# Another order of products' consumers in the first up-projection pair, and of feature sums and adds in the embedding gate

### What does this kernel compute?

```python
def finish_layer(x, o_a, o_b, ga, gb, p_emb, w_oa, w_ob, w_o, g_ffn, w_up, w_down, g_ple, w_ple_gate, w_ple):
    ...
    x = x + (jax.nn.sigmoid(ga) * ya + jax.nn.sigmoid(gb) * yb) @ w_o
    x = x + jnp.square(jax.nn.relu(rms_norm(x, g_ffn) @ w_up)) @ w_down
    x = x + jax.nn.sigmoid(rms_norm(x, g_ple) @ w_ple_gate) * (p_emb @ w_ple)
    return x
```

### What does the change do?

The order of the seven products on TensorE stays. The difference of weights t4 is made right behind t2. Product p3 goes to bank 2 instead of bank 6; c22 starts from p7 (copied by ScalarE ahead of p3) and takes p6, then p5 (before: it started from p5 and took p7, then p6). The third and fourth rounded sums (k = 2, 3) change places on ScalarE and VectorE. VectorE copies the feature sums behind the late low parts and the take of p6, instead of ahead of them. In the embedding gate's first unit TensorE waits for all chunks of x ahead of the first gate product and makes the feature sums behind two chunks of it instead of three; in the first two units VectorE does the three adds onto x ahead of the accounts of their squares, and ScalarE three sigmoids ahead of three squares. (In the first unit the embedding products come ahead of the gate's, and the counts waited for are named accordingly.)

```diff
@@ -2189,10 +2189,11 @@
 DOWN = ("d0", "d1", "d2", "d3")
 TOKENS = {"p1": 0, "p7": 1, "p6": 2, "p3": 3, "p5": 4, "p2": 5, "p4": 6}
 LAST = NP - 1
+LATE = (0, 1, 3, 2)
 C_NAMES = ("c11", "c12", "c21", "c22")
 QUADS = {True: ("c22", "c21", "c12", "c11"), False: ("c11", "c22", "c21", "c12")}
-COPIES = {True: ("c11", "c12", "c21", "c22"), False: ("c11", "c21", "c22")}
-TAKES = {True: ("c21+p3", "c22+p7", "c22+x", "c22f", "c21+p5", "c21f", "c12+x", "c12f", "c11+p2", "c11f"),
+COPIES = {True: ("c11", "c12", "c22", "c21"), False: ("c11", "c21", "c22")}
+TAKES = {True: ("c22+x", "c21+p3", "c22+p5", "c22f", "c21+p5", "c21f", "c12+x", "c12f", "c11+p2", "c11f"),
          False: ("c11+p2", "c11f", "c22+x", "c22f", "c21+z", "c21f", "c12f")}
 SUMS = {True: ("t3", "t1", "t2", "t4"), False: ("t1", "t2", "t3", "t4")}
 
@@ -2219,7 +2220,7 @@
 
 
     if i == 0:
-        return {"p1": 0, "p6": 0, "p4": 0, "p7": 2, "p3": 6, "p5": 4, "p2": 6}[name]
+        return {"p1": 0, "p6": 0, "p4": 0, "p7": 2, "p3": 2, "p5": 4, "p2": 6}[name]
     x = 2 * (i % 2)
     return {"p1": x, "p6": x, "p7": x, "p4": x, "p2": 2 - x, "p5": 4, "p3": 4}[name]
 
@@ -2498,12 +2499,23 @@
             round_mlp(act, g)
 
             def ple_pair(i):
-                for q in range(6):
+                def sigmoid(q):
                     act.wait_ge(g.free, i * 12 + ple.chunk + 2 * q + 1)
                     act.activation(g.sig[:, q % 2, :], g.ple_tmp[:, q % 2, :], ACT.Sigmoid).then_inc(g.sig_s, 1)
+
+                def square(q):
                     act.wait_ge(g.px_s, i * 6 + q + 1)
                     act.wait_ge(g.acc_s, i * 6 + 2 * NCH * KD + q)
                     act.activation(g.sq[:, :].unsqueeze(1), chunk_of(g.x, i, q), ACT.Square).then_inc(g.sq_s, 1)
+
+                if first(i):
+                    for q in range(3):
+                        sigmoid(q)
+                    for q in range(3):
+                        square(q)
+                for q in range(3 if first(i) else 0, 6):
+                    sigmoid(q)
+                    square(q)
             in_pairs(act, KD, ple_pair)
             take_y(g, act, 0)
 
@@ -2534,6 +2546,7 @@
     dve.tensor_tensor(g.k_sum[2][:, k, :], both[:, :], near, ALU.subtract).then_inc(g.k_sum_s, 1)
     if m == KD - 1:
         sum_weights(dve, g, 0, "t2")
+        sum_weights(dve, g, 0, "t4")
         low_of_both(dve, g, 0)
     dve.wait_ge(g.k_sum_s, 3 * m - 6)
     dve.tensor_tensor(g.k_sum[3][:, k, :], g.x[:, m, :HALF], g.k_sum[2][:, k, :], ALU.subtract).then_inc(g.k_sum_s, 1)
@@ -2541,7 +2554,7 @@
 
 def low_of_both(dve, g, k):
 
-    dve.wait_ge(g.late_hi_s, k + 1)
+    dve.wait_ge(g.late_hi_s, LATE.index(k) + 1)
     dve.tensor_tensor(g.k_lo[4][:, k, :], g.c[C_NAMES[k]][:, :], g.k_hi[4][:, k, :].bitcast(F32), ALU.subtract).then_inc(g.late_lo_dve, 1)
 
 
@@ -2977,13 +2990,13 @@
                 pe.wait_ge(g.free, st.chunk + NCH * KD)
                 pe.wait_ge(g.acc_s, NCH * KD)
                 sum_features(pe, g, g.rstd_bc, 5)
+                pe.wait_ge(g.copied_c, copies_until(0, "c22"))
                 pe.wait_ge(g.k_lo_dve, 2)
             elif name == "p5":
                 pe.wait_ge(g.stat_s, 2)
                 pe.wait_ge(g.late_lo_dve, 4)
             elif name == "p4":
-                pe.wait_ge(g.taken, takes_until(0, "c21+p3"))
-                spread_products(pe, g, 0, 3, CW, takes_until(0, "c22+p7"))
+                spread_products(pe, g, 0, 3, CW, takes_until(0, "c21+p3"))
                 pe.wait_ge(g.taken, takes_until(0, "c22+x"))
                 pe.wait_ge(g.late_lo_dve, 6)
             elif name == "p2":
@@ -2992,7 +3005,7 @@
         elif name == "p1":
             if i == 1:
                 pe.wait_ge(g.bc_got, 3)
-            pe.wait_ge(g.taken, takes_until(i - 1, "c22+p7" if i == 1 else "c11+p2"))
+            pe.wait_ge(g.taken, takes_until(i - 1, "c21+p3" if i == 1 else "c11+p2"))
         elif name == "p2":
             pe.wait_ge(g.taken, takes_until(i - 1, "c12+x" if i == 1 else "c12f"))
         elif name == "p6":
@@ -3039,7 +3052,7 @@
         return
     product = {"x": {"c12": "p4", "c22": "p6" if i == 0 else "p7"}.get(name), "z": "p3"}.get(label[4:], label[4:])
     dve.wait_ge(g.m_done, DONE[i, product])
-    dve.wait_ge(g.copied_c, copies_until(i, name))
+    dve.wait_ge(g.copied_c, copies_until(i, "c21" if (i, label) == (0, "c22+x") else name))
     dve.wait_ge(g.taken, at - 1)
     dve.tensor_tensor(halved(c), halved(c), halves_of(g, bank_of(i, product)), ALU.add).then_inc(g.taken, 1)
 
@@ -3070,17 +3083,17 @@
 
     low_of_last(dve, g, 2)
     add_square(dve, g, g.rstd_bc, NCH - 1, NCH * KD)
+    low_of_both(dve, g, 1)
     low_of_last(dve, g, 3)
-    low_of_both(dve, g, 1)
-    sum_weights(dve, g, 0, "t4")
+    low_of_both(dve, g, 3)
     low_of_both(dve, g, 2)
-    low_of_both(dve, g, 3)
-    copy_feature_sums(dve, g)
     low_late(dve, g, 6, 0, g.late_lo_dve)
     low_late(dve, g, 6, 1, g.late_lo_dve)
+    take(dve, g, 0, "c22+x")
+    copy_feature_sums(dve, g)
     make_factors(dve, g, 0)
-    for label in ("c21+p3", "c22+p7", "c22+x"):
-        take(dve, g, 0, label)
+    take(dve, g, 0, "c21+p3")
+    take(dve, g, 0, "c22+p5")
     take_factors(dve, g, 0, 3, CW)
     for label in ("c22f", "c21+p5", "c21f"):
         take(dve, g, 0, label)
@@ -3152,12 +3165,12 @@
 def copy_c(act, g, i, name):
 
 
-    product = {"c11": "p1", "c12": "p7", "c21": "p6", "c22": "p5"}[name]
+    product = {"c11": "p1", "c12": "p7", "c21": "p6", "c22": "p5" if i else "p7"}[name]
     act.wait_ge(g.m_done, DONE[i, product])
     if i:
         act.wait_ge(g.a_lo_s, quads_until(i - 1, name))
     else:
-        act.wait_ge(g.late_lo_dve, C_NAMES.index(name) + 1)
+        act.wait_ge(g.late_lo_dve, LATE.index(C_NAMES.index(name)) + 1)
     act.activation(halved(g.c[name][:, :]), halves_of(g, bank_of(i, product)), ACT.Copy).then_inc(g.copied_c, 1)
 
 
@@ -3181,13 +3194,14 @@
     high_of_sum(act, g, KD - 1, 2)
     high_entry(act, g, 0, "p6")
     copy_c(act, g, 0, "c11")
+    high_of_both(act, g, 1)
     high_of_sum(act, g, KD - 1, 3)
     high_entry(act, g, 0, "p3")
-    high_of_both(act, g, 1)
+    high_of_both(act, g, 3)
+    copy_c(act, g, 0, "c12")
+    copy_c(act, g, 0, "c22")
     high_of_both(act, g, 2)
     high_entry(act, g, 0, "p5")
-    high_of_both(act, g, 3)
-    copy_c(act, g, 0, "c12")
     high_late(act, g, 6, 0)
     high_late(act, g, 6, 1)
     copy_c(act, g, 0, "c21")
@@ -3195,7 +3209,6 @@
     high_late(act, g, 5, 0)
     high_late(act, g, 5, 1)
     high_entry(act, g, 0, "p2")
-    copy_c(act, g, 0, "c22")
     gain_first(act, g, 1, "w11")
     gain_first(act, g, 1, "w12")
     high_entry(act, g, 1, "p1")
@@ -3335,20 +3348,34 @@
 
 def take_embedding(dve, g, st, i):
 
-    for q in range(6):
+    def embed(q):
         c = q % 3
         x = chunk_of(g.x, i, q)
 
-        gate, embedding = (q, 3 + q) if first(i) and q < 3 else (2 * q, 2 * q + 1)
+        gate, embedding = (3 + q, q) if first(i) and q < 3 else (2 * q, 2 * q + 1)
         dve.wait_ge(g.full, i * 12 + st.chunk + gate + 1)
+        if q >= 2 or not first(i):
+            dve.wait_ge(g.sig_s, i * 6 + q - 1)
         dve.tensor_tensor(g.ple_tmp[:, q % 2, :], g.bank[:, 2 * c, :CH], g.rstd_bc[:, c * CH:(c + 1) * CH], ALU.mult).then_inc(g.free, 1)
         dve.wait_ge(g.full, i * 12 + st.chunk + embedding + 1)
         dve.wait_ge(g.sig_s, i * 6 + q + 1)
         dve.tensor_tensor(g.ple_hg[:, q % 2, :], g.bank[:, 2 * c + 1, :CH], g.sig[:, q % 2, :], ALU.mult).then_inc(g.free, 1)
         dve.wait_ge(g.free, i * 12 + st.chunk + 2 * q + 2)
         dve.tensor_tensor(x, x, g.ple_hg[:, q % 2:q % 2 + 1, :], ALU.add).then_inc(g.px_s, 1)
-        add_square(dve, g, g.total, c, i * 6 + st.square + q + 1)
+
+    def account(q):
+        x = chunk_of(g.x, i, q)
+        add_square(dve, g, g.total, q % 3, i * 6 + st.square + q + 1)
         dve.tensor_scalar(x, x, g.gains[:, 3, bass.ds(i * 2 + q // 3, 1)], None, ALU.mult).then_inc(g.pdone_s, 1)
+
+    if first(i):
+        for q in range(3):
+            embed(q)
+        for q in range(3):
+            account(q)
+    for q in range(3 if first(i) else 0, 6):
+        embed(q)
+        account(q)
 
 
 def add_square(dve, g, total, c, at):
@@ -3395,12 +3422,12 @@
         for c in range(NCH):
             embedding(c)
         pe.wait_ge(g.w_split, st.unit + 1)
-        for c in range(NCH):
-            if c == 2:
-                pe.wait_ge(g.x_added, ENDS_OF_CHUNKS)
-            gate(c, range(6))
+        pe.wait_ge(g.x_added, ENDS_OF_CHUNKS)
+        gate(0, range(6))
+        gate(1, range(6))
         pe.wait_ge(g.acc_s, 2 * NCH * KD)
         sum_features(pe, g, g.rstd_bc, 7)
+        gate(2, range(6))
         for c in range(NCH):
             gate(c, range(6, KD))
         spread_products(pe, g, 1, 2, CH)
```

### What does the profiler show before the change?

The page is one execution under the profiler, slowest core; times in us unless marked ns, Lnnn a source line. Parts: engine busy times, 40 slices in busy tenths (PEclk is TensorE's granted clock), DMA queues, the critical chain, the costliest instruction groups (busy, mean ns, idle before and its releaser), DMA issues. The chain is left out here.

```text
span 1916.2 us, 35091 instructions
## 1 busy us (share of the span) xinstructions
PE 1840.3 (96%) x13805; PEld 1701.3 (89%) x13805; DVE 1017.6 (53%) x2111; ACT 659.3 (34%) x1296; POOL 715.5 (37%) x568
## 2 busy tenths in 40 slices
PE   8999999999899999899999999999999999999897
PEld 7977799998766667789999999999999999998897
DVE  5144122222848884885435755455555555558574
ACT  5232123233544444661124323333322222344112
POOL 5322123221514100105643644444544444449450
PEclk9999999999999999999999999999999999999998
DMA  7333386551012107206511322222222322240102
GB/s 239 101 130 111 108 241 190 166 173 62 12 34 62 29 27 213 75 2 207 164 45 44 132 91 92 97 98 89 94 100 89 133 93 94 94 155 12 34 23 91
DMA packets 170268, 193.84 MB, mean 101 GB/s; under 512 B 17530, under 2 KB 142298, under 8 KB 169474
## 3 DMA queue, kind: packets, MB, share of 16 engines
q1 hardware_dynamic: 152866, 161.85, 26.7%
q10 hardware_dynamic: 14816, 28.12, 4.1%
q0 software_dynamic: 2432, 1.74, 0.4%
HBM read 161.13 MB, written 63.97 MB: 117 GB/s over the span
## 5 line engine op out<-in xcount | busy, mean ns | idle before, releaser
L2853 POOL TENSOR_TENSOR e_lo<-raw,e_hi 128x512 fp32r<-128x512 f32 x160 | 225.9, 1416 | 263.4 <-ACT e_hi L2843 263.4
L2928 PE MATMUL bank<-k_hi,e_hi 128*128 128x264 f32 x896 | 256.9, 287 | 5.6 <-POOL e_lo L2853 5.6
L2930 PE MATMUL bank<-k_hi,e_lo 128*128 128x264 f32 x896 | 256.1, 286 | 0.0
L2929 PE MATMUL bank<-k_lo,e_hi 128*128 128x264 f32 x896 | 255.7, 285 | 0.0
L2953 PE MATMUL bank<-a_hi,e_hi 128*128 128x352 f32 x768 | 249.2, 325 | 5.8 <-DVE x_res L3066 4.1
L3066 DVE TENSOR_TENSOR x_res<-bank,x_res 128x352 f32<-128x352 f32 x384 | 196.7, 521 | 108.3 <-PE bank L2955 106.5
L2954 PE MATMUL bank<-a_lo,e_hi 128*128 128x352 f32 x768 | 247.9, 323 | 0.0
L2955 PE MATMUL bank<-a_hi,e_lo 128*128 128x352 f32 x768 | 247.8, 323 | 0.0
L2843 ACT ACTIVATE e_hi<-raw 128x512 fp32r<-128x512 f32 x160 | 100.2, 627 | 231.5 <-PE bank L2955 173.2
L2928 PEld LDWEIGHTS bank<-k_hi,e_hi 128*128 128x128 f32 x896 | 170.3, 190 | 6.1 <-issue 6.0
L2930 PEld LDWEIGHTS bank<-k_hi,e_lo 128*128 128x128 f32 x896 | 170.3, 190 | 0.0
(11 more groups left out here) (378 smaller groups left out, 4202.2 us busy)
## 6 DMA issues: line engine op xcount, KB each, us to landing
raw<-in_w_up SPq DMA_DIRECT2D x64, 256.0 KB, 2.8
raw<-in_w_down SPq DMA_DIRECT2D x64, 256.0 KB, 2.6
gate_d<-gate_out ACTq DMA_DIRECT2D x16, 528.0 KB, 3.8
f_gates<-gate_d ACTq DMA_DIRECT2D x24, 352.0 KB, 4.3
w_stage_gates<-in_w_in SPq DMA_DIRECT2D x16, 512.0 KB, 6.8
ws_ring<-in_cache_win_k SPq DMA_DIRECT2D x8, 1024.0 KB, 5.7
ws_ring<-in_cache_win_v SPq DMA_DIRECT2D x8, 1024.0 KB, 6.4
ls_keys<-in_cache_ckv SPq DMA_DIRECT2D x64, 128.0 KB, 2.2
```

The source lines that it names most:

```text
L2853: pool.tensor_tensor(g.e_lo[s][:, :], source_of(g, i, name), g.e_hi[s][:, :].bitcast(F32), ALU.subtract).then_inc(g.e_ready, 1)
L2928: pe.matmul(out, w[:, k], a, start=k == 0 and not onto, stop=False, skip_group_check=onto)
L2929: pe.matmul(out, w[:, k], b, start=False, stop=False, skip_group_check=onto)
L2930: last = pe.matmul(out, v[:, k], a, start=False, stop=k == 3, skip_group_check=onto)
```

### How long did it take before?

| what | us |
|---|---|
| median of 3 runs (lowest, highest) | 1919.87 (1919.18, 1920.1) |
| the profiled execution: its own time | 1917.9 |
| the profiled execution: its span | 1916.2 |
| TensorE busy | 1840.3 (96% of the span) |
| VectorE busy | 1017.6 (53%) |
| ScalarE busy | 659.3 (34%) |
| GpSimd busy | 715.5 (37%) |

### Faster or slower?

The edit hardly moved the run time (-0.39%).

The changed kernel took 1911.95 us (median of 6 runs), beside 1919.53 us for the kernel before in its 6 runs. The ratio is 0.9961, with a 95% interval of 0.995 to 0.9973: 0.39% faster, between 0.27% and 0.5%. (One run of 2586.97 us is in the median's count and not in the ratio.)

A forecast was written before the change was run, and what follows sets the result against it. The prediction took TensorE (96% busy) to bound the kernel. It put 3.4 us on the first pair (3.7 + 4.0 - 1.2 - 1.4 - 1.7) and about 4.8 us on the gate, together 8.2 us: 1911.7 us, range 1907.8 to 1916.2.

The forecast's parts named there:

- three terms: Embedding gate: feature sums one chunk earlier 1.8 us, clock drop gone 1.7 us, second ple_tmp wait gone 1.6 us; about 4.8 us.
- The feature sums one chunk earlier: Embedding gate: sums about 2.1 us earlier, the moved chunk fills TensorE's 2.5 us wait for the diagonal; 1.8 us gained.
- The clock drop behind that wait: Embedding gate: the low TensorE clock behind the 2.5 us wait for the diagonal should go; 1.7 us gained.
- The second wait for ple_tmp: Embedding gate: with the adds ahead of the squares, TensorE's second wait for ple_tmp, 1.6 us, goes.
- little is left or won: Embedding gate: the first of TensorE's two waits for ple_tmp was given no size of its own.
- p6 3.7 us earlier by the early t4: First pair: VectorE makes t4 near 1048.5 instead of 1052.19, so p6, which waited 4.6 us, starts about 3.7 us earlier.
- 4.0 us of clock saved behind it: First pair: p6's short wait no longer drops the clock (0.54 over 5 us); with the partial drop after, some 4 us.
- 1.2 us for p5: First pair, a cost: p5 overwrites the feature sums' bank and waits about 1.2 us for their copy.
- 1.4 us for the diagonal of the roots: First pair, a cost: the diagonal leaves TensorE idle about 2.8 us where it was 1.4; 1.4 us subtracted.
- 1.7 us of clock behind that: First pair, a cost: the wait for the diagonal drops the clock briefly, as behind the gate's 2.5 us wait; 1.7 us lost.
- given back: First pair: costs of copying the feature sums behind the late low parts and p6's take: 1.2, 1.4 and 1.7 us.
- the last two terms: First pair, costs: longer TensorE wait for the diagonal (2.8 us instead of 1.4) and 1.7 us of clock behind it.

### Why was the prediction right, and where it was not?

The kernel before took 1919.53 us and the change 1911.95 us (ratio 0.9961, 0.995 to 0.9973). The prediction said 1911.7 us, in a range from 1907.8 to 1916.2. The main cause of the gain is the embedding gate: its part alone brought the kernel to 1912.98 us beside 1918.87 (ratio 0.9971, that is 5.6 us), and in the trace of the whole change the gate takes 120.4 us instead of 125.1.

**The gate: 4.8 us forecast, 4.7 measured.** The forecast had three terms, which add up to 5.1 us; the 4.8 it gave for them names nothing for the difference. The feature sums one chunk earlier fill TensorE's wait for the diagonal (1.8 us): that wait of 2.5 us is gone and the spread of the roots starts 1.8 us earlier, counted from the first embedding product. The clock drop behind that wait goes (1.7 us): the clock was 1.00 there instead of 0.57. The second wait for ple_tmp goes (1.6 us): it is gone. Of the first wait for ple_tmp "little is left or won": in its place TensorE waited 1.8 us for GpSimd's split of the next weights, which took back 0.6 us of the rest.

What the forecast did not see is how the two edits hang together. In the traces the earlier sums alone gained 0.9 us, with no measurable change of the time (0.9996, 0.9987 to 1.0006), the adds ahead alone 2.0 us, and both 5.0. That both give more than the sum rests on the traces; the intervals of the times would allow a plain sum. With the sums early, VectorE's account of the first chunk (adding its squares and scaling x) meets GpSimd's split of the weights: a scaling that takes 0.40 us took 2.50 us beside it, the second chunk's ple_tmp came 7.9 us behind the first, TensorE waited 2.2 us and lost 1.7 us of clock. With the adds ahead of the accounts ple_tmp comes 3.3 us behind the first, ahead of TensorE's need, and the accounts come behind GpSimd's split: the first unit's scalings took 0.39 to 0.40 us each.

**The first pair: 3.4 us forecast, 1.3 in the trace of the whole change, 2.8 in the trace of that part alone, whose times say 3.5 (1.7 to 5.4).** The size is near, but this step was wrong in what makes it, so that it came out near is luck. The prediction summed on TensorE: p6 3.7 us earlier by the early t4, 4.0 us of clock saved behind it, less 1.2 us for p5, 1.4 us for the diagonal of the roots and 1.7 us of clock behind that. What the traces show is a shorter chain to the spread of the roots (TensorE's product of the diagonal with ones): it starts 24.1 us behind the output projection instead of 26.9, and from there to the next down product it is 14.1 us both before and with the first pair's part alone, 15.6 us in the whole change's trace, where the clock dropped behind the spread.

- The 3.7 us were 2.2 us: GpSimd's low part of the weights, now earlier, ran beside VectorE's sum, which took 1.78 us instead of 0.70, and the low part that p6 needs came behind it.
- The clock still fell behind p6's wait, which was 2.4 us instead of 4.6: 0.71 over 5 us where it had been 0.54, which is 0.9 us saved. The rest of the 4.0 us was put on a second drop that was not p6's. Before, the clock was at 0.76 and 0.50 again in the four microseconds from 1062 us, right behind the 18 one-column products of the feature sums, with TensorE never idle.
- The failed step: what TensorE saves ahead of the diagonal was counted in full as a gain of the kernel. The spread can't start until the diagonal is ready, and in the new order VectorE's own work holds the copy of the feature sums on which the diagonal hangs, so an earlier p6 doesn't bring it nearer. TensorE came to the spread 4.4 us sooner, and the spread started 2.8 us sooner. With the whole change but t4 late, p6 waited 4.4 us again, the diagonal was ready at 24.1 us, and the kernel took 1911.09 us beside 1911.95: t4 has no share in the whole change's gain that can be measured. In the old order the copy waits for TensorE, and with t4 early as the only edit the diagonal was ready 2.6 us sooner; in the one trace of it the clock behind a wait of 3.2 us took that back, but that execution was the slowest of ten, and the median was 2.4 us lower (0.4 to 4.2), so its worth there stays open.
- The late copy of the feature sums was booked as a cost ("given back"). It gives the largest part of what the spread gains. The copy came at about the same time as before, at 1062.0 us (0.4 us sooner, counted from the output projection), but VectorE's late low parts then lay ahead of it, and GpSimd's root, 3.9 us long beside them, took 2.1 us. That puts the diagonal's end 2.2 us nearer to the output projection (24.0 us instead of 26.2), with t4 late as well (24.1). The wait of 1.2 us forecast for p5 did not come.
- Another 0.6 us, which the forecast didn't have, go with p3's move to bank 2. Before, the spread wrote the bank in which p3's product lay, and started 0.7 us behind the diagonal, with VectorE's first take behind it; after, it started 0.1 us behind the diagonal. No run has this edit by itself.
- The sizes of the last two terms were right in the whole change's trace: 3.0 us of wait instead of 1.4, and 1.7 us of clock lost behind it. But the diagonal was not later, as the forecast had it; TensorE came to it sooner. In the trace of the first pair's part alone the wait was 1.5 us and no drop followed it.

The remaining 1.6 us between the medians' 7.6 and the traces' 6.0 are not assigned; the profiled execution of before was 1.6 us under its median.

The lengthened lines of VectorE agree with the Trainium skill: its page "SBUF — State Buffer", section "Who interferes with whom", says that VectorE and GpSimd share a pair of ports and that the one that issues second is blocked until the other is done; it names VectorE's tensor_tensor with both inputs in SBUF, and tensor_scalar where it can run with two ports. The traces agree: VectorE's sum in the first pair took 1.78 us instead of 0.70 and ended 0.6 us behind GpSimd's low part, and the scaling took 2.50 us instead of 0.40 and ended 0.2 us behind GpSimd's split. The first line of GpSimd's root, 1.08 us instead of 0.20 and ended 0.1 us behind VectorE's late low part, agrees for the other direction.

### What carries over to other kernels?

Find the chain that a stage's end hangs on, here feature sums, copy, root, diagonal, and ask at each link what holds it. Here the copy waited for the busiest engine before and for VectorE's own work after, so the same earlier start reached the diagonal in the old order and not in the new one; where it doesn't, a shortened wait of the busiest engine, its clock included, is only moved. Where two engines slow each other, look at what they run at the same moment: putting side work ahead of a short chain shortened the chain though it began no sooner, and putting it behind the chunks that the busiest engine needs moved it past the other engine's work. Two reorderings can each be worth little alone and more together, so take both traces before one of them is dropped. And look at where a traced execution stands among its kernel's times before its trace is taken for all of them.

### What did the runs show of the hardware?

- What a short wait costs behind itself is no simple function of its length. Waits of TensorE of 1.4 and 1.5 us (the first pair) and of 1.8 us (the gate of the whole change) had no drop of the clock behind them, and 2.2 us in the gate had one in both traces with such a wait; 2.5 us (the gate before) cost 1.7 us, 3.0 us (the first pair of the whole change) 1.7 us too, but 3.2 us (t4 early as the only edit) left the clock at its lower level (0.50, that is 1.2 GHz) for 6 us. The Trainium skill, in its page "TensorE: Matmul & The Clock Gate", section "What's actually happening", says of the start of matmul activity that the point of transition moves from run to run; no run here separates that from the length of the wait.
- The clock also fell without any wait, behind the one-column products of the feature sums (0.76 and 0.50 over 1062 to 1066 us before; not at all behind the same products at 1057 to 1059 us in the whole change). Between the sums and the diagonal such a drop cost nothing.
- The same code of the first pair took from 41.0 to 42.6 us in four traces, with the clock alone at different places: 41.0 to 41.3 us where it fell ahead of the diagonal, 42.6 where it fell behind. At this size a trace says why, and only the repeated times say how much.
